# A fourth buffer in the ring of U, and the closing product of a pass written in place

## The edit

`NU` goes from 3 to 4. The row `yt` is dropped: at the end of a pass the product of `acc` with `GAf` is written over `acc` itself, and the first copy into `acc` in the next pass waits for the add that reads the product instead of for the product.

```diff
-NU = 3
+NU = 4
...
-        yt = sb(esB, "yt", [128, D])
...
             if n % 2 == 0 and CAST_U(p):
-                S.wait_ge(pool, "umm", 2 * (p - NU) + 1)
+                if p >= NU:
+                    S.wait_ge(pool, "umm", 2 * (p - NU) + 1)
...
                     if ch > 0:
-                        S.wait_ge(dve, "y_ga", (ch // NCH - 1) * TPG + k)
+                        S.wait_ge(dve, "y_add", (ch // NCH - 1) * TPG + k)
...
-            if t > 0:
-                S.wait_ge(dve, "y_add", t - 1)
-            S.then_inc(dve.tensor_tensor(out=yt[:], in0=acc[:, k, :], in1=GAf[:], op=ALU.mult), "y_ga", t)
+            S.then_inc(dve.tensor_tensor(out=acc[:, k, :], in0=acc[:, k, :], in1=GAf[:], op=ALU.mult), "y_ga", t)
             S.wait_ge(dve, "y_ga", t)
             S.wait_ge(dve, f"xf{t % 4}", t)
-            S.then_inc(dve.tensor_tensor(out=xf[t % 4][:], in0=yt[:], in1=xf[t % 4][:], op=ALU.add), "y_add", t)
+            S.then_inc(dve.tensor_tensor(out=xf[t % 4][:], in0=acc[:, k, :], in1=xf[t % 4][:], op=ALU.add), "y_add", t)
```

## What the kernel has to compute

```python
def peer(h, w_query, sub_keys, u_tab, v_tab):
    ...
        eid = jnp.take_along_axis(cid, pos, axis=-1)
        g = jax.nn.softmax(best, axis=-1)
        u = jnp.take(u_tab, eid, axis=0)
        act = jax.nn.gelu(jnp.einsum('td,thkd->thk', xb, u).astype(jnp.float32))
        vv = jnp.take(v_tab, eid, axis=0)
        return jnp.einsum('thk,thkd->td', (g * act).astype(vv.dtype), vv)

def trunk_layer(x, mods, lw, attend, h0_f, h0_b):
    ...
    x = x + ga2 * peer(h2, pq, psk, pu, pv)
```

## The kernel as it stood

| | us |
|---|---|
| median of 3 runs (3027.2 to 3310.66) | 3034.39 |
| the profiled execution, its own time | 3046.49 |
| its span, slowest core (2) | 3045.5 |
| spans of the eight cores | 3022.5 to 3045.5 |
| TensorE matmul busy | 2597.7 (85%) |
| VectorE busy | 1911.3 (63%) |
| ScalarE busy | 979.9 (32%) |
| mean granted clock of the eight cores | 0.912 to 0.920 |

### Its profile

One profiled execution on the slowest core, in us unless ns is written; L12 is line 12 of the kernel. 1 busy time (PEld: TensorE's weight loads), 2 busy tenths in 40 slices (PEclk: granted clock), 3 DMA queues, 4 the chain that ended last, 5 costly groups with the idle time before them and its releaser, 6 DMA issues.

```text
span 3045.5 us, 44768 instructions; the slowest of 8 cores (3022.5 to 3045.5 us)
## 1 busy us (share of the span) xinstructions
PE 2597.7 (85%) x13305; PEld 1236.7 (41%) x13305; DVE 1911.3 (63%) x5550; ACT 979.9 (32%) x1602; POOL 249.5 (8%) x357
## 2 busy tenths in 40 slices
PE   6777772764456899998899999999999999999997
PEld 2322241422224344444434445544444554444443
DVE  0153220698987578987458899847789983433334
ACT  2335432354535112433211144421124442211111
POOL 0222130211210000000000000000000000000000
PEclk8998776986568999999999999999999999999998
DMA  8989999698833977899977567876656787766662
GB/s 234 152 130 183 160 151 184 119 112 125 145 111 161 248 214 208 236 246 242 226 212 215 165 203 235 263 226 213 198 170 211 242 256 228 234 193 189 201 187 90
DMA packets 247642, 587.53 MB, mean 193 GB/s; under 512 B 14896, under 2 KB 148688, under 8 KB 217840
## 3 DMA queue, kind: packets, MB, share of 16 engines
q1 hardware_dynamic: 207840, 415.47, 46.7%
q0 software_dynamic: 39568, 169.20, 29.4%
HBM read 560.30 MB, written 158.37 MB: 236 GB/s over the span
## 4 chain that ended last, share of the span: by engine, by line
PE 63%; DMA 14%; DVE 13%; issue 6%; ACT 2%; SPq 1%; POOL 0%; another core or an unknown queue 0%; DVEq 0%; ACTq 0%; POOLq 0%
PE pp_psX L1519 24%; PE pp_psY L1530 24%; PE pp_psW L1508 3%; PE pp_psS L1486 2%; DMA sb_wk<-wk_scr 2%; PE pp_psX L772 2%; DMA sb_U<-u_scr 2%; PE pp_psW L523 2%; DMA sb_U<-peer_ut 2%; DMA sb_wqT<-w_qT 2%; PE pp_psX L756 1%; DMA x_scr<-sb_xo 1%; DVE sb_hotB L1723 1%; DMA sb_wr<-w_in 1%; PE pp_psX L801 1%
## 5 line engine op out<-in xcount | busy, mean ns | idle before, releaser
L1519 PE MATMUL pp_psX<-sb_h2T,sb_U 128*128 128x512 bf16 x4096 | 975.9, 381 | 52.9 <-DMA sb_U<-u_scr 49.8
L1530 PE MATMUL pp_psY<-sb_V,sb_P 128*128 128x512 bf16 x4096 | 967.7, 379 | 10.8 <-DVE sb_acc L1748 9.8
L1573 ACT ACTIVATE sb_gl<-pp_psX 128x512 bf16<-128x512 f32 x512 | 305.0, 597 | 1183.9 <-PE pp_psX L1519 1168.8
L1519 PEld LDWEIGHTS pp_psX<-sb_h2T,sb_U 128*128 128x128 bf16 x4096 | 393.1, 98 | 499.6 <-issue 67.6
L1530 PEld LDWEIGHTS pp_psY<-sb_V,sb_P 128*128 128x128 bf16 x4096 | 392.3, 98 | 453.8 <-issue 20.6
L1735 DVE TENSOR_TENSOR sb_P<-sb_gl,sb_Wc 128x512 bf16<-128x512 bf16 x512 | 216.2, 422 | 474.1 <-ACT sb_gl L1573 306.6
L1748 DVE TENSOR_TENSOR sb_acc<-pp_psY,sb_acc 128x512 f32<-128x512 f32 x480 | 329.5, 686 | 155.4 <-PE pp_psY L1530 152.5
L1565 ACT ACTIVATE sb_Wst<-pp_psW 128x512 bf16<-128x512 f32 x512 | 300.5, 596 | 312.7 <-PE pp_psW L1508 295.0
L1508 PE MATMUL pp_psW<-sb_hotA,sb_hotB 128*128 128x128 bf16 x2048 | 209.8, 229 | 21.5 <-DVE sb_hotB L1726 12.7
L1508 PEld LDWEIGHTS pp_psW<-sb_hotA,sb_hotB 128*128 128x128 bf16 x2048 | 160.9, 102 | 136.3 <-issue 46.1
L1723 DVE TENSOR_TENSOR sb_hotB<-sb_iota,sb_ijgT 128x1024 bf16<-128x1024 bf16 x256 | 184.1, 719 | 23.7 <-PE pp_psW L1508 23.4
(11 more groups left out here) (181 smaller groups left out, 2177.6 us busy)
## 6 DMA issues: line engine op xcount, KB each, us to landing
sb_U<-u_scr SPq DMA_DIRECT2D x240, 512.0 KB, 6.3
sb_V<-v_scr SPq DMA_DIRECT2D x120, 1024.0 KB, 6.8
gate_scr<-sb_Wst POOLq DMA_DIRECT2D x64, 1024.0 KB, 9.5
sb_Wc<-gate_scr SPq DMA_DIRECT2D x64, 1024.0 KB, 12.0
sb_wm<-w_mod SPq DMA_DIRECT2D x24, 1024.0 KB, 12.9
u_scr<-peer_ut POOLq DMA_DIRECT2D x48, 512.0 KB, 31.0
v_scr<-peer_vt POOLq DMA_DIRECT2D x48, 512.0 KB, 33.0
sb_wk<-wk_scr SPq DMA_DIRECT2D x16, 1024.0 KB, 12.2
```

The source lines that it names most:

```text
L1519: mm = pe.matmul(psX[n % 2][:], lhsT=U[n // 2 % NU][:, n % 2, kc, :], rhs=h2T[g % 2][:, kc, :], start=(kc == 0), stop=(kc == KC - 1))
L1530: mm = pe.matmul(psY[n % 2], lhsT=P[ch % 2][:, b, k * 128:(k + 1) * 128], rhs=V[(2 * ch + half) % 3][:, b, :], start=(b == 0), stop=(b == ...
L1573: S.then_inc(act.activation(out=gl[n % 3][:], in_=psX[n % 2][:], func=AF.Gelu_apprx_tanh), "gelu", n)
```

## A guess before measuring

TensorE was taken to bound the expert passes; 40 us of waits for U plus 10 us of clock made 50 us, 44 us likeliest after losses. Expected 2990 us, range 2968 to 3026.

## Timing with the edit

Faster: a run takes 0.53% less time than it did.

With the change the kernel took 3024.43 us (median of 18 executions, lowest 3015.11) against 3046.34 us for the kernel before on the same chips (lowest 3027.2). The ratio is 0.9947, 95% interval 0.9933 to 0.9961: 0.53% faster, about 16 us of the 44 us forecast. In some executions of both kernels one die runs at a lower clock; ratios leave them out, the medians do not, so from here on only ratios are compared.

What follows compares the result with a forecast made beforehand.

Steps and rivals of the forecast that it cites:

- TensorE sets the time, and the chain of cast, store and load stalls it: Expert passes: TensorE bounds; mostly in the first, it waits for U behind cast, store and load, 37.2 us in the costliest episode.
- The change can reach 49.8 us of waits for U: TensorE's 7 waits for U, 49.8 us, longest 15.1, mostly in the first pass, are reachable; about 40 us go.
- Each wait shrinks by up to 7.8 us: At each of TensorE's 7 waits for U, a fourth buffer saves up to 7.8 us; the costliest episode keeps 6.0 us.
- 10 us of clock regained: After waits for U, TensorE's matmuls run at a lower granted clock; over all the waits 10 us come back.
- 6 us will not stay: Of 50 us, 44 stay: transfers on DMA engines 95% busy may slow, and SyncE waits for the cast before loading Wc.
- The danger named: First pass: SyncE's wait for the cast delays Wc in all 16 chunks, TensorE stalls 80 us, total about 3070 us.
- The in-place product costs nothing: On VectorE multiply and add are consecutive and the copies into acc come after both, so no cost was found.

## Looking back

### Why the prediction was wrong: right cause, and half as much to be had

The main cause of the measured gain of 0.53% is that the cast of every fourth pair of U in the first pass starts one pair of blocks earlier, and with it the store and the load that follow it in order. Waits for U inside the pass fell from 25.3 to 6.1 us, mean of the eight cores. With four buffers but the casts issued as late as before the ratio was 1.0026 [0.9993, 1.0059] and the waits were back at 25.0 us; with the casts of U and their stores left out (every fourth pair then reads the data of the pair before it) four buffers did no better than three (passes of 538.4 and 536.6 us). A share of the in-place product in the 0.53% is not excluded: with it alone, in three buffers, the ratios were 0.997 [0.9952, 0.9988] and 0.9988 [0.9964, 1.0012], though the pass was no shorter (572.7 and 566.5 us, 567.7 before).

The forecast was 44 us less and a time of 2990 us. Point by point:

- **TensorE sets the time, and the chain of cast, store and load stalls it: right.** With three buffers, and only the load of the next pair issued ahead of the wait for the cast and of the store, the ratio was 0.996 [0.9935, 0.9985] and half of the waits were gone.
- **The change can reach 49.8 us of waits for U: the step that failed.** That row held the wait of 15.1 us for the very first pair, which ends at 998.20 us, before any block has run. The prediction expected it to go with an earlier cast of pair 3, but that cast, the first of the pass, was issued at 1003.89 us, after the wait had ended. The fourth buffer did not shorten it: 15.3 us with the casts issued late and 14.9 us with none, 15.4 us before, and 18.2 us with the full change. What then remained, 37.5 us with the waits for the cast itself, was that of the core with the most of them; the eight cores had 17.8 to 37.5 us, mean 25.3. The kernel with no casts of U and three buffers gives the limit: its pass was 31.1 us shorter than before, idle time, low clock and DMA work of the casts together. Its time was 0.9858 [0.979, 0.9926] of that before, about 43 us with an interval of 22 to 64. So 44 us is what leaving the casts out altogether gave by time, and more than it gave by the traces; a deeper ring leaves the casts in, and of the 31.1 us it took 18.7.
- **Each wait shrinks by up to 7.8 us: right in kind.** Three quarters of the time inside the pass went, 19.2 us of 25.3. The term was sized 40 us and measured 19.2.
- **10 us of clock regained: 5.6 us.** The time lost in this pass at a granted clock of one half, 1.2 instead of 2.4 GHz (the length of each such interval times the half that is missing), was 16.1 us before and 10.5 after, mean of the cores.
- **6 us will not stay: nearly the right size, in part in another place.** The waits for `wk`, most of them at the start of the second pass, grew from 5.9 to 10.1 us (14.0 us for the longest on the slowest core), and the wait for the first pair of U from 15.4 to 18.2 us. The reason given, slower transfers on busy DMA engines, did show: between 1300 and 1500 us a load of U took 11.8 us from issue to landing before and 16.2 after, mean of the cores, at most 19.7 and 33.5. What this costs by itself was not measured. The longer first wait belongs to the early cast: with a fourth buffer the cast of pair 3 is issued together with the first loads. It is 17.7 to 19.2 us in all four profiles that issue it so early, and 14.8 to 15.4 us in all seven that do not, the one with four buffers and late casts among them.
- **The danger named, the gate load `Wc` held up behind the cast so that TensorE stalls: the delay came once, the stall did not.** Before, VectorE waited for `Wc` once, ahead of the first chunk. After, six of the eight cores have one more such wait between 1386 and 1422 us, of 2.2 to 12.4 us. With four buffers and the casts issued one pair later VectorE waited 31.4 us more, mean of the cores. In none of these kernels do TensorE's waits in the first pass name the gated products `sb_P`.
- **The in-place product costs nothing: right.** Alone it was 0.997 and 0.9988 in two runs. Whether it brings something, up to about 0.3%, stays open; its traces show 0.3 us at the end of the kernel.

The sum of the measured terms: 19.2 (U) + 5.6 (clock) - 4.2 (`wk`) - 2.8 (first wait) = 17.8 us, beside 16 us of time. The pass itself is 18.7 us shorter (567.7 to 549.0), less 2.8 for the first wait 15.9 us. Sum and time agree better than one profile of each kernel can vouch for: three kernels with the ring and casts as before had passes of 566.5 to 572.7 us.

The Trainium skill, "Perfetto Trace Analysis", section "Optimization Strategy", says that the same gap repeating on the engine that should be saturated can mean too few buffers. This trace bears it out in part: the fourth buffer took 19.2 us of such gaps, but moving one load ahead of one wait took 12.7 us of them with the buffers as they were.

### What to carry to other kernels

Before a row of waits becomes the size of a gain, look at when each wait ends: one that ends before the first block of the loop belongs to the start, and the ring does not touch it. Take such sums from all cores: here the slowest core was the one with the most of these waits, half as much again as the mean. And where a load stands behind a wait for another transfer on an in-order queue, try the order first: it gave 0.4% here for no memory, and the extra buffer 0.5%, with intervals that overlap. Last, the order on a queue delays whatever stands behind the wait: look for the loads there too, not only for the one that the change is about.

### What the runs showed of the hardware

DMA engines that were 91% busy at 233 GB/s between 1300 and 1500 us still took more: 97% and 262 GB/s once TensorE stalled less, on the slowest core of either kernel; in the mean of the eight cores it was 93% and 249 GB/s, then 97% and 262 GB/s. The busy share of a stretch in which the consumer stalls was no sign that the transfers had reached their limit. But the single load paid for it: a load of U took 16.2 us to land instead of 11.8, mean of the cores.

A cast issued together with the loads of SyncE's queue made the first of them land later, although they are on different queues and SyncE does not wait for the cast. From the issue of that load to the first block it took 11.6 us before and 13.5 after, mean of the cores; 13.5 to 14.7 us in the four profiles with the early cast and 10.3 to 11.6 in the seven without. The rest of the 2.8 us of longer first wait is that the load was issued 0.8 us later, which kernels without the early cast show as well (3.8 to 4.8 us after TensorE's last matmul before it). The Trainium skill, "DMA: Bandwidth & Descriptors", section "SWDGE vs HWDGE vs iDMA", states that inside a DMA engine the queues fed by GpSimd and by SyncE are different and are served in turn; the later first load agrees with that, though no run here separates it from other causes.
